# Short depthwise convolutions from four shifted copies of 32-channel groups, in a hybrid decoder trunk

### Which function is being tuned?

```python
def causal_depthwise_conv(x, w):          # y[t, c] = sum_k w[k, c] * x[t - (K-1) + k, c]
    k_w, c = w.shape
    return lax.conv_general_dilated(x, w[:, None, :], (1,), [(k_w - 1, 0)],
        dimension_numbers=("NWC", "WIO", "NWC"), feature_group_count=c)

for l in range(4):
    u = rms_norm(x, pre_mix_g[l]) @ w_in[l]                   # 1024 -> 2560
    u_conf, u_sc, u_att, u_lru = jnp.split(u, [512, 1280, 2048], axis=-1)
    # A: GLU, 31-tap depthwise conv, group norm, swish
    y_a = conformer_conv_mixer(u_conf, ...)
    # B: b_gate * causal_depthwise_conv(c_gate * xs, sconv_w)            3 taps
    y_b = short_conv_mixer(u_sc, sconv_w[l])
    # C: causal block-sparse attention, top-3 past blocks of 256 + own block
    y_c = moba_attention(u_att)
    # D: xc = causal_depthwise_conv(xr, lru_conv_w) + b (4 taps), gates r and i
    #    from block-diagonal products of xc, linear scan over t, times gelu(gate)
    y_d = rglru_mixer(u_lru, ...)
    y = jnp.concatenate([y_a, y_b, y_c, y_d], axis=-1) @ w_out[l]
    x = x + rms_norm(y, post_mix_g[l])
    m = jnp.square(jax.nn.relu(rms_norm(x, pre_mlp_g[l]) @ mlp_w1[l])) @ mlp_w2[l]
    x = x + rms_norm(m, post_mlp_g[l])
```

### What was edited?

Both short convolutions now read a new buffer `zq` (128 x 4 x 512 bf16, 4 KB per partition): for each of four groups g of 32 channels, partitions 32j to 32j + 31 hold the group shifted by j steps. One matmul with a 128 x 32 matrix then sums four taps of a group, and four of them, one for each group, fill the bank. The 3-tap filter gets a zero as its first tap. `zq` is filled by 16 copies of the SyncE queue for each of the four short convolutions of a stage, in the order r0, s0, s1, r1; each filling waits until the convolution before has read the buffer. The weights `dgs` (16 matrices of 128 x 32) are built once for a layer and no longer four times in a stage. The order of the chain is another, and the weight ring has 9 slots.

```diff
-NPL = 124
+NPL = 126
-NWB = 11
+NWB = 9
 CHAIN = [
-    (("conv", "r", 0), 1), (("sout", 0), 1), (("xc", 0), 2), (("bd", 0), 2), (("conv", "s", 0), 3),
-    (("conv", "c", 0), 3), (("dgs", 1), 3), (("ri", 0), 3), (("zc", 0), 3), (("cen", 0), 4), (("mean", 0), 4),
-    (("zr", 1), 4), (("dg", 1), 5), (("ix", 0), 5), (("conv", "s", 1), 5), (("sout", 1), 7), (("scan", 0), 8),
-    (("var", 0), 9), (("conv", "r", 1), 10), (("rs", 0), 11), (("swish", 0), 12), (("xc", 1), 12),
-    (("conv", "c", 1), 13), (("cout", 0), 13), (("zc", 1), 15), (("mean", 1), 17), (("cen", 1), 17), (("bd", 1), 18),
-    (("ri", 1), 19), (("ix", 1), 19), (("var", 1), 20), (("rs", 1), 21), (("scan", 1), 22), (("swish", 1), 23),
-    (("cout", 1), 25)]
+    (("zq", "s", 0), 0), (("conv", "r", 0), 1), (("xc", 0), 4), (("bd", 0), 4), (("zq", "s", 1), 4), (("ri", 0), 5),
+    (("ix", 0), 5), (("conv", "c", 0), 6), (("conv", "s", 0), 7), (("zc", 0), 7), (("sout", 0), 7), (("mean", 0), 8),
+    (("cen", 0), 8), (("zr", 1), 8), (("scan", 0), 10), (("zq", "r", 1), 10), (("conv", "s", 1), 10),
+    (("sout", 1), 11), (("dg", 1), 12), (("var", 0), 12), (("rs", 0), 13), (("conv", "r", 1), 14), (("swish", 0), 14),
+    (("conv", "c", 1), 15), (("xc", 1), 15), (("cout", 0), 16), (("zc", 1), 18), (("mean", 1), 20), (("cen", 1), 20),
+    (("bd", 1), 21), (("ri", 1), 22), (("ix", 1), 23), (("var", 1), 23), (("rs", 1), 24), (("scan", 1), 25),
+    (("cout", 1), 29), (("swish", 1), 29)]
...
-            out += [..., ("rg", i, 0), ("rg", i, 1)]
+            out += [..., ("rg", i, 0), ("zq", i, "r", 0), ("rg", i, 1)]
...
-        dgs = sb("dgs", [128, 7, 128], BF16)
+        dgs = sb("dgs", [128, 16, 32], BF16)
+        zq = sb("zq", [128, 4, T], BF16)
...
+                elif kind == "zq":                                   # SyncE
+                    i, grp, c = a
+                    src = gr if grp == "r" else gs
+                    for j in range(4):
+                        sp.wait_ge(*(a_rg.at(("r", i, c)) if grp == "r" else v_cx.at((i, c))))
+                        sp.wait_ge(*v_pad.at((grp, i, c)))
+                        before = {("r", 0): (i - 1, "r", 1), ("s", 0): (i, "r", 0), ("s", 1): (i, "s", 0), ("r", 1): (i, "s", 1)}[grp, c]
+                        if before[0] >= 0:
+                            sp.wait_ge(*p_conv.at(before))
+                            sp.wait_ge(*d_zq[j].at(before))
+                        for g in range(4):
+                            q = e.dma_start(out=zq[32 * j:32 * j + 32, g, :], in_=src[32 * g:32 * g + 32, c, 29 + j:541 + j])
+                            q.then_inc(*d_zq[j].up(a, 16))
...
-                    elif grp == "s":                                 # TensorE, conv
-                        src, taps, ntap, reader = gs, dgs[:, 0:3, :], 3, (v_sc, (i, c))
-                        pe.wait_ge(*v_cx.at((i, c)))
-                        pe.wait_ge(*v_dg.at((i, c, "s")))
                     else:
-                        src, taps, ntap, reader = gr, dgs[:, 3:7, :], 4, (a_lru, ("xc", i, c))
-                        pe.wait_ge(*a_rg.at(("r", i, c)))
-                        pe.wait_ge(*v_dg.at((i, c, "s")))
+                        reader = (v_sc, (i, c)) if grp == "s" else (a_lru, ("xc", i, c))
+                        for j in range(4):
+                            pe.wait_ge(*d_zq[j].at(a))
+                        pe.wait_ge(*v_dg.at((i // 4, "s")))
...
-                    for k in range(ntap):
-                        off = 32 - (ntap - 1) + k
-                        q = e.matmul(psb[bank][:], lhsT=taps[:, k, :], rhs=src[:, c, off:off + T], start=(k == 0), stop=(k == ntap - 1))
+                    for g in range(4):
+                        at = (8 if grp == "r" else 0) + 4 * c + g
+                        q = e.matmul(psb[bank][32 * g:32 * g + 32, :], lhsT=dgs[:, at, :], rhs=zq[:, g, :], start=True, stop=True)
...
-                elif kind == "dgs":                                  # VectorE
-                    i, c = a
+                elif kind == "dgs" and a[0] % 4 == 0:
+                    l = a[0] // 4
...
-                    for at, n, base in ((0, 3, 110), (3, 4, 116)):
-                        w = par[:, l * NPL + base + c * n:l * NPL + base + (c + 1) * n]
-                        q = e.tensor_tensor(out=dgs[:, at:at + n, :], in0=identb.unsqueeze(1).broadcast_to([128, n, 128]), in1=w.unsqueeze(2).broadcast_to([128, n, 128]), op=ALU.mult)
-                        q.then_inc(*v_dg.up((i, c, "s")))
+                    w = par[:, l * NPL + 110:l * NPL + 126]
+                    e.tensor_tensor(out=dgs[:], in0=fold1.unsqueeze(1).broadcast_to([128, 16, 32]), in1=w.unsqueeze(2).broadcast_to([128, 16, 32]), op=ALU.mult).then_inc(*v_dg.up((l, "s")))
```

More of the change, by code:

```diff
@@ L140, in stage_order @@
             out += [("v", i, ts) for ts in range(4)]
-            out += [("q", i, 0), ("q", i, 1), ("table", "gelu_apprx_tanh_and_others"), ("rg", i, 0), ("rg", i, 1)]
+            out += [("q", i, 0), ("q", i, 1), ("table", "gelu_apprx_tanh_and_others"), ("rg", i, 0), ("zq", i, "r", 0), ("rg", i, 1)]
             if t >= 2:
@@ L232, in emit @@
     avg_d = dt("avg", [128, 128], F32, kind="ExternalInput").ap()
-    cb_d = dt("cb", [128, 288], BF16, kind="ExternalInput").ap()
+    cb_d = dt("cb", [128, 320], BF16, kind="ExternalInput").ap()
     kc_d = dt("kconst", [2, 64, S], BF16, kind="ExternalInput").ap()
@@ L270, in emit @@
         avg32 = sb("avg", [128, 128], F32)
-        cb = sb("cb", [128, 288], BF16)
+        cb = sb("cb", [128, 320], BF16)
         identb, trib, fold = cb[:, 0:128], cb[:, 128:256], cb[:, 256:288]
+        fold1 = cb[:, 288:320]
         onesb = sb("onesb", [128, 128], BF16)
@@ L285, in emit @@
         d_zr = [sig("d_zr%d" % j) for j in range(4)]
+        d_zq = [sig("d_zq%d" % j) for j in range(4)]
         d_kc = [sig("d_kc%d" % h) for h in range(4)]
@@ L948, in vector_program @@
                         head("r", gr, i, c)
-                elif kind == "dgs":
-                    i, c = a
-                    l = i // 4
+                elif kind == "dgs" and a[0] % 4 == 0:
+                    l = a[0] // 4
                     dve.wait_ge(*d_cb.at("in"))
[L953 to L958, removed]
-                    for at, n, base in ((0, 3, 110), (3, 4, 116)):
-                        w = par[:, l * NPL + base + c * n:l * NPL + base + (c + 1) * n]
-                        q = e.tensor_tensor(out=dgs[:, at:at + n, :], in0=identb.unsqueeze(1).broadcast_to([128, n, 128]), in1=w.unsqueeze(2).broadcast_to([128, n, 128]), op=ALU.mult)
-                        q.then_inc(*v_dg.up((i, c, "s")))
+                    if l:
+                        dve.wait_ge(*p_conv.at((4 * l - 1, "r", 1)))
+                        dve.wait_ge(*p_conv.at((4 * l - 1, "s", 1)))
+                    w = par[:, l * NPL + 110:l * NPL + 126]
+                    e.tensor_tensor(out=dgs[:], in0=fold1.unsqueeze(1).broadcast_to([128, 16, 32]), in1=w.unsqueeze(2).broadcast_to([128, 16, 32]), op=ALU.mult).then_inc(*v_dg.up((l, "s")))
                 elif kind == "dg":
@@ L1071, in _prep_consts @@
     fold = np.tile(0.5 * np.eye(32, dtype=np.float32), (4, 1))
-    cb = np.ascontiguousarray(np.concatenate([cb, fold], axis=1)).astype(bf)
+    fold1 = np.tile(np.eye(32, dtype=np.float32), (4, 1))
+    cb = np.ascontiguousarray(np.concatenate([cb, fold, fold1], axis=1)).astype(bf)
     s = np.arange(S)
@@ L1103, in _prep_inputs @@
     v2 = lambda v: v.reshape(2, 128).T
-    cw = lambda w: w.reshape(w.shape[0], 2, 128).transpose(2, 1, 0).reshape(128, w.shape[0] * 2)
     packed = lambda w: np.concatenate([np.zeros_like(w[:1]), w]).reshape(8, 4, 2, 4, 32).transpose(1, 4, 2, 0, 3).reshape(128, 64)
+    packed4 = lambda w: w.reshape(4, 2, 4, 32).transpose(0, 3, 1, 2).reshape(128, 8)
     for l in range(NL_ALL):
@@ L1120, in _prep_inputs @@
         par[:, b + 46:b + 110] = packed(f("conf_dw_w")[l])
-        par[:, b + 110:b + 116] = cw(f("sconv_w")[l])
-        par[:, b + 116:b + 124] = cw(f("lru_conv_w")[l])
+        par[:, b + 110:b + 118] = packed4(np.concatenate([np.zeros_like(f("sconv_w")[l][:1]), f("sconv_w")[l]]))
+        par[:, b + 118:b + 126] = packed4(f("lru_conv_w")[l])
     bd = np.zeros((NL_ALL, 128, 4, 128), np.float32)
```

### What does the profiler show before the change?

The page is one execution under the profiler, slowest core; times in us unless marked ns, Lnnn a source line. Parts: engine busy times, 40 slices in busy tenths (PEclk is TensorE's granted clock), DMA queues, the critical chain, the costliest instruction groups (busy, mean ns, idle before and its releaser), DMA issues.

```text
span 3315.5 us, 50412 instructions; the slowest of 8 cores (3301.5 to 3315.5 us)
## 1 busy us (share of the span) xinstructions
PE 3104.4 (94%) x15456; PEld 1426.9 (43%) x15456; DVE 1726.5 (52%) x3019; ACT 1497.6 (45%) x2547; POOL 781.8 (24%) x1484
## 2 busy tenths in 40 slices
PE   5499999999899999999999999999999999999987
PEld 2244444444344444444444444444444444444433
DVE  2446364554647356373654646455473654645462
ACT  3545453553435345363443536346343444636401
POOL 2022212122231222212222221222322222221221
PEclk9799999999999999999999999999999999999998
DMA  9288979889898998979989898987989989797886
GB/s 207 35 133 117 165 133 148 163 122 179 138 152 163 144 172 119 156 130 144 191 125 178 128 140 162 139 170 109 157 167 142 187 125 164 130 142 137 125 146 111
DMA packets 247856, 480.19 MB, mean 145 GB/s; under 512 B 33456, under 2 KB 54832, under 8 KB 243504
## 3 DMA queue, kind: packets, MB, share of 16 engines
q0 software_dynamic: 212544, 386.49, 78.1%
q10 hardware_dynamic: 4176, 60.82, 5.6%
q1 hardware_dynamic: 30880, 29.66, 3.4%
HBM read 811.99 MB, written 33.55 MB: 255 GB/s over the span
## 4 chain that ended last, share of the span: by engine, by line
PE 74%; DVE 9%; issue 8%; ACT 7%; DMA 2%; SPq 0%; DVEq 0%; ACTq 0%; POOL 0%; POOLq 0%
PE ps L604 27%; PE ps L420 26%; PE ps L593 6%; PE ps L421 4%; DVE sb_hid L984 3%; PE ps L516 2%; PE ps L534 2%; DVE sb_hid L986 2%; PE ps L457 2%; DVE sb_hA L865 2%; DMA sb_wb<-w_in 1%; ACT sb_pt L729 1%; PE ps L561 1%; PE ps L578 1%; PE ps L486 1%
## 5 line engine op out<-in xcount | busy, mean ns | idle before, releaser
L405 POOL DMA_DIRECT2D sb_wb<-w x1024 | 540.5, 528 | 1716.3 <-PE ps L421 1089.5
L420 PE MATMUL ps<-sb_hB,sb_wb 128*128 128x512 bf16 x3584 | 864.9, 381 | 53.9 <-DVE sb_hid L986 53.6
L604 PE MATMUL ps<-sb_hid,sb_wb 128*128 128x512 bf16 x4096 | 896.6, 379 | 0.1
L604 PEld LDWEIGHTS ps<-sb_hid,sb_wb 128*128 128x128 bf16 x4096 | 400.7, 98 | 483.6 <-issue 0.6
L420 PEld LDWEIGHTS ps<-sb_hB,sb_wb 128*128 128x128 bf16 x3584 | 343.1, 98 | 470.5 <-issue 102.7
L729 ACT ACTIVATE sb_pt<-ps 128x512 bf16<-128x512 f32 (+3 forms) x640 | 321.4, 531 | 414.1 <-PE ps L519 176.2
L420 PE MATMUL ps<-sb_hA,sb_wb 128*128 128x512 bf16 x2016 | 500.3, 390 | 8.5 <-DVE sb_hA L865 7.3
L984 DVE TENSOR_SCALAR sb_hid<-ps 128x512 bf16<-128x512 f32 x512 | 352.0, 687 | 192.0 <-PE ps L421 188.8
L828 ACT COPY sb_R<-ps 128x512 f32<-128x512 f32 x256 | 150.0, 586 | 615.7 <-PE ps L604 516.5
L986 DVE TENSOR_TENSOR sb_hid<-sb_hid,ps 128x512 bf16<-128x512 bf16 x512 | 352.3, 688 | 54.7 <-DVE sb_hid L984 1.8
L871 DVE TENSOR_TENSOR sb_pt<-sb_pt 128x1024 bf16<-128x1024 bf16 x64 | 44.2, 691 | 630.6 <-ACT sb_pt L832 630.6
(11 more groups left out here) (112 smaller groups left out, 2549.0 us busy)
## 6 DMA issues: line engine op xcount, KB each, us to landing
sb_wb<-w POOLq DMA_DIRECT2D x1024, 256.0 KB, 5.5
sb_wb<-w_in POOLq DMA_DIRECT2D x320, 256.0 KB, 5.9
sb_wb<-w_out POOLq DMA_DIRECT2D x128, 256.0 KB, 4.6
xs<-sb_x ACTq DMA_DIRECT2D x12, 2048.0 KB, 13.2
sb_x<-xs ACTq DMA_DIRECT2D x12, 2048.0 KB, 13.1
sb_R<-sb_gc SPq DMA_DIRECT2D x512, 33.8 KB, 4.9
out<-sb_x ACTq DMA_DIRECT2D x4, 2048.0 KB, 8.8
sb_x<-x SPq DMA_DIRECT2D x3, 2048.0 KB, 26.4
```

Source lines behind the costliest of these rows:

```text
L405: e.dma_start(out=wb[slot][:], in_=w_d[l, j]).then_inc(*d_wb[slot].up(key, 16))
L420: e.matmul(psb[bank][:], lhsT=wt[:, kc, :], rhs=h[:, kc, :], start=(kc == 0), stop=False)
L604: q = e.matmul(psb[bank][:], lhsT=wt[:, k, :], rhs=hid[:, 8 * qt + k, :], start=(qt + k == 0), stop=(qt == 3 and k == 7))
```

### What were the times without the change?

| | |
|---|---|
| median of 3 | 3314.51 us |
| profiled execution, its own time | 3317.09 us |
| its span, slowest core | 3315.5 us (cores 3301.5 to 3315.5) |
| granted TensorE clock, mean of a core | 0.980 to 0.984 |
| TensorE matmul busy | 3104.4 us (94%), 15456 |
| VectorE busy | 1726.5 us (52%) |
| ScalarE busy | 1497.6 us (45%) |
| weight slices | 1024 of w1 and w2, 320 of w_in, 128 of w_out; 4.6 to 5.9 us from issue to landing |
| queue of the weights | 78.1% of the 16 DMA engines' span |

### What was expected?

The prediction took TensorE, busy 94% of the span, to set the time. Waits 255 + 35, less 44 saved and 30 given back, make 216 us, plus a little for clock: 3545 us, range 3430 to 3660.

### Did it help?

The edit cost 10.7% of the run time.

The changed kernel takes 3668.17 and 3669.53 us, 10.7% more than the kernel before: ratio 1.1074, 95% interval 1.1042 to 1.1106. The other executions, among them two of 3848.6 and 3982.67 us, ran with one die at a lower clock than the other and are left out here and in all that follows. The profiled execution took 3669.53 us; its slowest core spans 3667.8 us, 352.3 us more than before, at a mean granted clock of 0.940 (0.981 before). The forecast was 3545 us, at most 3660.

The account below looks back on a forecast made before the run.

Parts of the forecast that it names:

- The waits: At the short convolutions, TensorE waits for refills of `zq`: 255 us over 15 stages, plus some 35 us in the first.
- The clock: After the pauses of TensorE, a lower clock adds a little on top of the 216 us; 14.5 us in the total.
- The saving: On TensorE, 256 narrow matmuls (15.3 us) replace 224 full-width ones (32.9 + 26.7 us), saving 44 us.
- Given back: At the MLP's matmuls, TensorE waits 53.9 us, mostly for VectorE; pauses let VectorE catch up, perhaps 30 us back.
- The nine weight slots: In the weight ring, nine slots in place of eleven leave about seven slices of 1.7 us; their loss costs nothing.
- The side on which the time could have come out otherwise: New copies land within three slots, 9 us; nothing waits, 44 us saved, 3270 us; chance of faster 0.08.

### Why the direction was right and the size too small

**The main cause.** The kernel is 10.7% slower because TensorE stands still, two or three times in every stage (43 times in all), until a refill of the one buffer `zq` has been issued and has landed: 289.3 us of waits at the short convolutions, and 91 us that its other matmuls take longer because the clock has dropped in the pauses. With the copies left out, the narrow matmuls reading their sources in place, and all else as in the changed kernel, it took 3311 us, 0.16% under the kernel before, at a clock of 0.98.

**What stretches a refill.** The largest single part is the number of issues in one queue. With 4 copies of 128 rows in place of 16 of 32, the same bytes, the kernel took 3486 us in place of 3669, which is 182 us of the 354 us lost, and the waits fell from 289 to 158 us. Then the next limit shows, the 2 MB load of x in slot 8: with the load cut as well it took 3383 us, while cutting the load alone in the changed kernel brought only 18 us, little more than the scatter of the times. No run gives the copies another queue or the convolutions a second buffer. The queue is also shared: with the copies made but not awaited, the long convolution waited 122 us for its own 16 copies, which stand behind them, and the kernel took 3455 us.

**The waits: right in kind, and to 1 us by luck.** The forecast took 0.70 us for each of 16 issues and 5.6 us of landing, 16 us for a refill, and from slots of 3 us derived waits of 0, 7 and 10 us at the second, third and fourth short convolution, 17 us in a stage, and some 35 in the first. Measured means over the 15 later stages: 2.9, 7.8 and 6.5 us, together 17.2; the first stage had 31.1 us. The sum was 255 + 35 = 290 against 289.3. Two of its parts missed and cancelled. The second convolution does wait, 4.2 to 6.8 us in the six stages with t = 0 or 1 (t = i mod 4, the tile's number in its layer) from the fifth on: 21 to 24 us pass there from the first convolution to the second, and the six slots between them hold only 14 us of work in the stage i = 4 (905.95 - 6.69 - 885.28). The copies for it are issued while the 2 MB store of x is under way, and the last of them lands 6.9 us after its issue, in the mean of the 15 stages; no run leaves the store out, so its part is not shown. The fourth waits less than 10, because its own copies were quicker than forecast: 5.6 us until the queue has issued the long convolution's copies (5.5 forecast), then 0.62 us for each issue in place of 0.70, and 3.3 us from the last issue to its landing in place of 5.6, 18.5 us from convolution to convolution in place of 22.

**The clock: the step that failed.** "A little goes on top for a lower clock" put 14.5 us into the total; it was 91. TensorE's busy time rose by 65.6 us although the short convolutions fell by 25.8, so the other matmuls took 91.4 us more. The granted clock says the same: TensorE's busy time, each piece of it weighted with the part of full clock that was missing, comes to 39 us in the kernel before, 38 us without the copies (a trace that lacks 295 of 15488 matmul records) and 134 us in the changed kernel, 95 us more, its short convolutions included. One pause shows how: TensorE stopped at 915.4 us, the granted clock stood at 0.50 between 921 and 927 us, and about 4.5 us of work after the restart at 922.96 ran at half speed, a loss of some 2.2 us. Spread over the 43 waits, 91.4 us make 2.1 us each. The Trainium skill, TensorE: Matmul & The Clock Gate, section "What's actually happening", says that throttled is the default state and activity is what releases it; the trace agrees, with 0.50 at the end of this pause of 7.5 us and full clock back some 4.5 us after the matmuls resume. The kernel before held the rows that should have warned (stretch, its length, busy time and count of TensorE, weight loads, VectorE, ScalarE and GpSimd, then the granted clock, the DMA share and GB/s):

```profile
50.00:115.00 65.00, 41.93 (x223) 17.80 (x221) 22.61 (x37) 41.90 (x71) 6.22 (x12) 0.86 0.55 96
115.00:180.00 65.00, 39.68 (x173) 17.72 (x173) 28.26 (x47) 28.11 (x46) 9.37 (x18) 0.78 0.42 62
300.00:3315.00 3015.00, 2890.47 (x14401) 1331.71 (x14398) 1593.38 (x2802) 1350.31 (x2304) 726.82 (x1377) 0.99 0.89 147
```

From 300 us on TensorE was idle for 4% of the time and the clock was 0.99; between 50 and 180 us it was idle for over a third, and the clock was 0.86 and 0.78.

**The saving: too large by 18 us.** The forecast priced 256 narrow matmuls by the long convolution's 1024, 0.06 us each, and expected 44 us. A group of four stands alone and takes 0.40 us, 0.10 us each: 25.7 us in all with no pauses, a saving of 34 in busy time (29 us when counted from the start of a group to the start of the next matmul). Right behind a pause it takes 0.62 us, which made 33.8 us and left 25.8.

**Given back: nothing, where 30 us were expected.** The wait of the MLP's matmuls fell from 53.9 to 36.1 us, but one of 17.3 us for ScalarE came up at the sum of squares, most likely by the new order of the chain, and smaller ones elsewhere, so TensorE's idle time outside the short convolutions stayed as it was (208.5 against 209.5 us).

The four errors are clock +77, saving +18, given back +29 and waits -2 (289.3 - 1.6, since the kernel before waited 1.6 us there, against 290). They make 122 of the 124 us between 3545 us and the measured 3669. **The nine weight slots** were rightly given nothing: put alone into the kernel before they gave a ratio of 0.9998 (0.9986 to 1.0010).

The side on which the time could have come out otherwise was that nothing waits and 44 us are saved, 3270 us. Even with no copies at all it was 3311 us: of the 29 us saved, 17 went into the new wait at the sum of squares and more into smaller ones (7 us more for `zr`, 9 more at the attention's scores), against which the MLP's waits fell by some 11.

### What carries over to other kernels?

Count the issues, not only the bytes: 16 small copies took 10 us of a queue before the last one even started, and every other batch of that queue stands behind them. A single buffer that is read, refilled and read again puts issue plus landing in series between two uses; lay the uses at least that far apart in the shortest stage, not in a mean one, and look at what large transfer starts in that gap. And price a pause of TensorE at more than its length: here a wait of 7 us brought some 4.5 us of half-speed work behind it, a loss of 2 us, a third on top.

### What did the runs show of the hardware?

- An issue on SyncE's queue took 0.58 us in the median and one followed the next every 0.62 us in the median, with 32 rows to a copy; a refill's 16 took 9.8 to 13.7 us; with 128 rows to a copy the median was 0.54 and 0.55 us. Four times the rows cost no more issue time.
- Small copies that are in flight with a 2 MB transfer of another queue land with it or some us after it. In the kernel with 4 copies for a refill, four copies of 128 KB issued from 1053.8 to 1055.7 us took 12.1 us in the median, beside a store of x that landed at 1063.0 us, and the profile's page gives 11.7 us in the median for those from gs and 5.1 for those from gr. The Trainium skill, DMA: Bandwidth & Descriptors, section "Queues, rings and completion order", says that a DMA engine goes round between the queues that have work for it, a packet at a time. How the packets interleaved is shown by no run here; that the load is what holds the small copies is shown by the run without it, whose waits fell from 158 to 68 us; its copies from gs still took 8.9 us in the median.
- A removed cost uncovered the next one each time: 16 issues hid the 2 MB load (18 us to be had), and with 4 issues the same load was worth 104 us.
